# Two transformer blocks in one kernel: half a filling group ahead of the first joint scores, the convolution's projection cut in other pieces, and the first rows in two loads

## The edit

Three places change. In joint attention, four of the filling group's eight steps are run after the heads are turned and before the first scores, and the other four where all eight stood. In the convolution, the first step of out2's tiles 0 and 1 is moved ahead of the first features, the second stays between the two groups of features, and the last two of the four come behind. At the start, the left half of x is loaded in two loads of 256 columns (256 KB each) instead of one; the second is issued behind the first quarter of the weights, and TensorE turns the first 256 columns before it waits for the second load.

```diff
--- before.py
+++ after.py
@@ -418,6 +418,7 @@
         context_loaded = sem("context_loaded")
         ident_loaded = sem("ident_loaded")
         first_gain_loaded = sem("first_gain_loaded")
+        x_first_loaded = sem("x_first_loaded")
         x_left_loaded = sem("x_left_loaded")
         first_quarter_loaded = sem("first_quarter_loaded")
         rope_loaded = sem("rope_loaded")
@@ -760,8 +761,10 @@
                     x_transposes(2, (2, 3), ("down", 0, 0, 1), ("down", 0, 1, 1))
                     ada_turn()
                 else:
+                    pe.wait_ge(x_first_loaded, 16)
+                    x_transposes(0, (0,))
                     pe.wait_ge(x_left_loaded, 16)
-                    x_transposes(0, (0, 1))
+                    x_transposes(0, (1,))
                 turned = [("qT", l, 0, b) for b in range(6)] + [("qT", l, 1, b) for b in range(6)]
                 for c in range(9):
                     turned_token = (lambda k, l=l: emptied("hT", 2 * l, k // 2)) if c == 0 else None
@@ -1074,7 +1077,7 @@
                 else:
                     turn_heads(1, 3, lambda c, t: nk[:, t, c * P:(c + 1) * P], 4, T4, 1, b, GATE_BANKS[2:])
 
-            def attention2(l, filler, per_pair):
+            def attention2(l, filler, per_pair, first=None):
                 U = units_of_block2(l)
                 attention_banks = [ATTENTION_BANKS]
 
@@ -1155,7 +1158,7 @@
                         second(2 * i - 1)
                     if i in late_heads[l]:
                         turn_late_heads(l, *late_heads[l][i])
-                    advance(filler, per_pair if i < PAIRS else 1000)
+                    advance(filler, first if first and i == 0 else per_pair if i < PAIRS else 1000)
                     if i:
                         values(i - 1)
                     ended_in[(2 + l, i)] = ended_in[(2 + l, "at")]
@@ -1214,7 +1217,8 @@
             ended_in[(2, "before")] = ended_in[(2, "at")]
             for j, b in ((1, 0), (1, 1), (0, 0)):
                 turn_joint_heads(j, b, ANY_BANK)
-            attention2(0, filler, 8)
+            advance(filler, 4)
+            attention2(0, filler, 8, 4)
 
             def taps_products(od):
 
@@ -1332,10 +1336,11 @@
             part_of_tiles(("out2", 0, 0), "out2", outs, (2, 3), steps=range(4), among=(6, 7))
             transform(1, 0)
             transform(1, 1)
+            part_of_tiles(("out2", 0, 0), "out2", outs, (0, 1), steps=range(1), among=HYENA_BANKS)
             features_back(0)
-            part_of_tiles(("out2", 0, 0), "out2", outs, (0, 1), steps=range(1), among=HYENA_BANKS)
+            part_of_tiles(("out2", 0, 0), "out2", outs, (0, 1), steps=range(1, 2), among=HYENA_BANKS)
             features_back(1)
-            part_of_tiles(("out2", 0, 0), "out2", outs, (0, 1), steps=range(1, 4), among=HYENA_BANKS)
+            part_of_tiles(("out2", 0, 0), "out2", outs, (0, 1), steps=range(2, 4), among=HYENA_BANKS)
             pe.wait_ge(*low_ready.at("y", 0))
             part_of_tiles(("out2", 0, 0), "out2", outs, (0, 1), steps=range(4, KD), ends=False)
             pe.wait_ge(*low_ready.at("y", 1))
@@ -1456,6 +1461,7 @@
                     for b in range(4):
                         norm_evacuate(0, 0, 0, (b,), due=False)
                         splits.next()
+                    act.wait_ge(x_first_loaded, 16)
                     act.wait_ge(x_left_loaded, 16)
                     act.wait_ge(x_loaded, 16)
                 else:
@@ -1987,6 +1993,7 @@
                     for b in range(4):
                         norm_evacuate(0, 0, 0, (b,), due=False)
                         splits.next()
+                    dve.wait_ge(x_first_loaded, 16)
                     dve.wait_ge(x_left_loaded, 16)
                     dve.wait_ge(x_loaded, 16)
                 norm_finish(2 * l, TILES, None)
@@ -2808,7 +2815,7 @@
         def _(sp):
             x_rows = A["x"][0].rearrange("(t p) n -> p t n", p=P)
             sp.dma_start(ident[:, :], C["ident"]).then_inc(ident_loaded, 16)
-            sp.dma_start(X[:, 0:TILES, 0:512], x_rows[:, :, 0:512]).then_inc(x_left_loaded, 16)
+            sp.dma_start(X[:, 0:TILES, 0:256], x_rows[:, :, 0:256]).then_inc(x_first_loaded, 16)
             masks = [(tri, C["tri"]), (mask_a.rearrange("p g n -> p (g n)"), C["mask_a"]), (mask_b, C["mask_b"]),
                      (mask_c.rearrange("p a n -> p (a n)"), C["mask_c"])]
             assert len(masks) == MASKS, len(masks)
@@ -2853,6 +2860,7 @@
                     dst = raw[:, s, 0:4 * (b - a)].rearrange("p (k n) -> p k n", k=4)
                     if n == 0:
                         sp.dma_start(dst[:, 0:2, :], rows(w[0:2 * P, a:b])).then_inc(first_quarter_loaded, 16)
+                        sp.dma_start(X[:, 0:TILES, 256:512], x_rows[:, :, 256:512]).then_inc(x_left_loaded, 16)
                         sp.dma_start(X[:, 0:TILES, 512:D], x_rows[:, :, 512:D]).then_inc(x_loaded, 16)
                         sp.dma_start(dst[:, 2:4, :], rows(w[2 * P:4 * P, a:b])).then_inc(half_loaded[s], 16)
                         continue
```

## The program it belongs to

```python
D_MODEL = 1024; SEQ = 256; DEPTH = 2; CTX_LEN = 256; GROUP_WIDTH = 512; HEAD_DIM = 64; N_Q_HEADS = 8
...
def hybrid_layer(x, norm_mix, w_in, w_out_a, w_out_b, w_out_c, w_o, norm_mlp, w_up, w_down, pos):
    h = rmsnorm(x, norm_mix)
    proj = h @ w_in
    ...
...
def global_gqa(q, k, v, k_ctx, v_ctx):
    ...
    k_all = jnp.concatenate([k_ctx, k], axis=1)
    v_all = jnp.concatenate([v_ctx, v], axis=1)
    scale = dh ** -0.5
    ...
    def one_block(q_blk):
        sc = jnp.einsum('bqkgd,bnkd->bkgqn', q_blk, k_all).astype(jnp.float32) * scale
        p = jax.nn.softmax(sc, axis=-1).astype(v_all.dtype)
        return jnp.einsum('bkgqn,bnkd->bqkgd', p, v_all)
    ...
...
def bidir_long_conv(z, h_fwd, h_bwd, d_skip):
    ...
    zf = jnp.fft.rfft(z.astype(jnp.float32), n=2 * n, axis=1)
    tf = jnp.fft.rfft(taps, n=2 * n, axis=0)
    y = jnp.fft.irfft(zf * tf[None], n=2 * n, axis=1)[:, :n]
    return (y + z.astype(jnp.float32) * d_skip.astype(jnp.float32)).astype(z.dtype)
...
def hyena_branch(u, conv_w, conv_b, w1, b1, w2, b2, freq, w3, d_skip):
    n = u.shape[1]
    filt = hyena_filters(n, w1, b1, w2, b2, freq, w3)
    uc = centred_depthwise_conv(u, conv_w, conv_b)
    parts = jnp.split(uc, HYENA_ORDER + 1, axis=-1)
    z = parts[0]
    for o in range(HYENA_ORDER):
        z = parts[o + 1] * bidir_long_conv(z, filt[:, o, 0], filt[:, o, 1], d_skip[o])
    return z

def even_mixer(p, p_ctx, ...):
    aq, ak, av, hu, ag, hg = split_cols(p, EVEN_SPLITS)
    ...
    y_a = global_gqa(q, k, v, k_c, v_c)
    y_b = hyena_branch(hu, conv_w, conv_b, w1, b1, w2, b2, freq, w3, d_skip)
    y = jnp.concatenate([y_a * jax.nn.silu(ag), y_b * jax.nn.silu(hg)], axis=-1)
    ...
...
def second_block(x, c, ctx, ...):
    for layer in range(DEPTH):
        ...
        p = jnp.matmul(h, w_in[layer])
        p_ctx = jnp.matmul(h_ctx, w_in[layer])
        ...
        x = x + gate[:, None] * jnp.matmul(y, w_out[layer])
        if need_ctx:
            x_ctx = x_ctx + c_gate * jnp.matmul(y_ctx, w_out[layer])
    return x
```

## Where the time went without the edit

| | |
|---|---|
| Median of 3 runs | 1416.58 us (1414.93 to 1416.75) |
| Profiled execution | 1417.11 us, span 1415.3 us |
| TensorE products (PE) busy | 1393.4 us (98%), 8200 instructions |
| Weight loads (PEld) busy | 1133.2 us (80%) |
| VectorE (DVE) busy | 878.1 us (62%) |
| ScalarE (ACT) busy | 754.9 us (53%) |
| GpSimd (POOL) busy | 126.2 us (9%) |
| Chain that ended last | PE 93%, DVE 4%, DMA 1%, ACT 1%, POOL 1% |
| Granted TensorE clock, mean | 0.998 |
| DMA | 222.24 MB, mean 157 GB/s |

### Profiler output for the unedited kernel

The page is one execution under the profiler, slowest core; times in us unless marked ns, Lnnn a source line. Parts: engine busy times, 40 slices in busy tenths (PEclk is TensorE's granted clock), DMA queues, the critical chain, the costliest instruction groups (busy, mean ns, idle before and its releaser), DMA issues.

```text
span 1415.3 us, 21087 instructions
## 1 busy us (share of the span) xinstructions
PE 1393.4 (98%) x8200; PEld 1133.2 (80%) x8200; DVE 878.1 (62%) x1589; ACT 754.9 (53%) x1252; POOL 126.2 (9%) x138
## 2 busy tenths in 40 slices
PE   7999999999999999999999999999999999999998
PEld 6887777799988788777789988877777757888886
DVE  4555667666544455556866666568654477768665
ACT  5545786455434454578545555344546532453883
POOL 3042000000000000000000000000213242011220
PEclk9999999999999999999999999999999999999999
DMA  9675336697655675433679756435324201174210
GB/s 316 237 162 145 123 120 248 198 259 218 198 189 179 217 248 170 138 111 115 222 219 284 200 180 201 160 115 150 89 50 115 82 30 46 47 229 119 91 31 30
DMA packets 184338, 222.24 MB, mean 157 GB/s; under 512 B 6939, under 2 KB 103765, under 8 KB 184240
## 3 DMA queue, kind: packets, MB, share of 16 engines
q1 hardware_dynamic: 179376, 211.65, 47.6%
q0 software_dynamic: 3824, 9.24, 3.1%
q10 hardware_dynamic: 1040, 0.00, 0.0%
HBM read 217.85 MB, written 3.03 MB: 156 GB/s over the span
## 4 chain that ended last, share of the span: by engine, by line
PE 93%; DVE 4%; DMA 1%; ACT 1%; POOL 1%; issue 1%; SPq 0%; DVEq 0%; ACTq 0%
PE bank L635 25%; PE bank L637 25%; PE bank L636 25%; PE bank L1141 2%; PE bank L1117 2%; PE bank L1104 2%; PE bank L722 1%; PE bank L652 1%; DMA raw<-in_w_up 1%; DVE w_low L1889 1%; PE bank L786 1%; PE bank L872 1%; PE bank L908 1%; PE bank L665 1%; PE bank L1281 1%
## 5 line engine op out<-in xcount | busy, mean ns | idle before, releaser
L1889 DVE TENSOR_TENSOR w_low<-raw,w_high 128x1024 fp32r<-128x1024 f32 x344 | 413.0, 1212 | 283.7 <-ACT w_high L1423 279.2
L1423 ACT ACTIVATE w_high<-raw 128x1024 fp32r<-128x1024 f32 x352 | 365.3, 1047 | 321.4 <-PE bank L637 249.0
L635 PE MATMUL bank<-w_high,acts_r 128*128 128x512 f32 (+1 forms) x848 | 339.0, 400 | 3.3 <-DVE w_low L1889 2.4
L637 PE MATMUL bank<-w_high,acts_r 128*128 128x512 f32 (+1 forms) x848 | 330.0, 389 | 0.0
L636 PE MATMUL bank<-w_low,acts_r 128*128 128x512 f32 (+1 forms) x848 | 329.9, 389 | 0.0
L635 PE MATMUL bank<-acts_r,w_high 128*128 128x256 f32 (+1 forms) x736 | 228.1, 310 | 1.7 <-DVE arena L2361 1.3
L637 PE MATMUL bank<-acts_r,w_low 128*128 128x256 f32 (+1 forms) x736 | 224.1, 304 | 0.0
L636 PE MATMUL bank<-acts_r,w_high 128*128 128x256 f32 (+1 forms) x736 | 223.8, 304 | 0.0
L635 PEld LDWEIGHTS bank<-w_high,acts_r 128*128 128x128 f32 x848 | 159.8, 188 | 48.1 <-issue 9.4
L637 PEld LDWEIGHTS bank<-w_high,acts_r 128*128 128x128 f32 x848 | 159.7, 188 | 36.7
L636 PEld LDWEIGHTS bank<-w_low,acts_r 128*128 128x128 f32 x848 | 159.9, 189 | 32.6 <-issue 0.2
(11 more groups left out here) (322 smaller groups left out, 1610.5 us busy)
## 6 DMA issues: line engine op xcount, KB each, us to landing
raw<-in_w_in SPq DMA_DIRECT2D x69, 1024.0 KB, 5.2
raw<-in_w_up SPq DMA_DIRECT2D x64, 512.0 KB, 6.9
raw<-in_w_down SPq DMA_DIRECT2D x32, 1024.0 KB, 5.0
raw<-in_w_ada SPq DMA_DIRECT2D x24, 1024.0 KB, 7.8
raw<-in_w_in SPq DMA_DIRECT2D x34, 512.0 KB, 5.2
raw<-in_w_o SPq DMA_DIRECT2D x8, 1024.0 KB, 7.8
raw<-in_w_out SPq DMA_DIRECT2D x8, 1024.0 KB, 5.1
raw<-in_w_out_c SPq DMA_DIRECT2D x4, 768.0 KB, 5.1
```

What stands on the lines that cost most here:

```text
L635: mm(o, lh, rh, start=start, stop=False)
L637: return mm(o, ll, rh, start=False, stop=stop)
L1423: run(A_(high, src, ACT.Copy), (high_ready, n + 1))
L1889: run(V.tensor_tensor(low, src, high.bitcast(F32), ALU.subtract), split_done(n))
```

## Timing with the edit

About level: a run takes 0.3% more time than it did.

The changed kernel takes 1421.46 us (median of 10 runs, 1418.19 to 1422.79) against 1416.74 us for the kernel before (10 runs, 1414.93 to 1417.59): a ratio of 1.003 with a 95% interval of 1.0021 to 1.004, so 0.3% slower.

What follows compares the result with a forecast made beforehand. TensorE, busy for 98% of the span, was taken as the bound, so only its waits can be won or lost. Attention +4.8, convolution -1.4 and first rows -0.9 sum to +2.5 us, about 1418.9 us, range 1415.8 to 1421.0.

Steps and rivals of the forecast that it cites:

- this bank and this wait: Joint attention: moved steps need the fourth filling group's bank, emptied at 985.17, so can't start before 985.2; scores after, +0.9 us.
- The second step: Joint attention: VectorE's maxima begin near 990.5, not 985.10; next two banks some 5 us later, about 3.4 us more TensorE waiting.
- the term for the low clock: Joint attention: perhaps half a microsecond more for products at the lower clock, as behind the old gap.
- the attention's part: Joint attention: +4.3 us together, perhaps half a microsecond more for the lower clock; +4.8 us in the sum.
- The term for the start: First rows: first product waits for 256 KB less and half the turning; 1.0 us earlier, partly lost to low clock: -0.9 us.
- The convolution's term: Convolution: the 1.54 us wait before the first features takes one step of two tiles, six products: -1.4 us.

## Looking back

### Why the prediction was right in its mechanism, and where its sizes were off

The prediction was 1418.9 us, with a range of 1415.8 to 1421.0 and the larger chance (0.50) on a difference within 0.2%. The measured median, 1421.46 us, lies 0.5 us above the range, and 4.7 us above the kernel before where +2.5 was forecast: the direction and the mechanism were right, two sizes were wrong, one term was missing, and what came, slower by over 0.2%, had been given 0.42.

The main cause of the loss is that TensorE now waits for PSUM banks (the memory that it writes its products into) that VectorE has not yet emptied: 6.85 us of waits in the stretch from the turned (transposed) heads to the first values of joint attention, 2.84 before, with the lower clock behind them. The first wait is for one bank. The four filling steps (half a group of the input projection's products, there to fill TensorE's gaps) that the change puts between the turned heads and the first scores need the bank of the first filling group, and VectorE empties it only after it has taken the low parts of the turned heads. TensorE waits 3.80 us for it, where the old order had two waits of 1.56 and 1.28 us with the scores between them. With these four steps as the only change the kernel took 1423.96 us, 7.5 more than before; with the rest of the change and without them, 1414.06, 2.4 less than before. With TensorE's order left as changed and VectorE made to empty that bank first, the wait fell to 0.29 us and the stretch from 26.68 to 22.68 us; the kernel took 1414.9 us, but 2.4 us of that gain lie ahead of the stretch and are not the bank's. The prediction named this bank and this wait: right.

The second step, that VectorE would start its maxima some 5 us late and hand over the next two banks late, was also right. It was put at 3.4 us of waiting; the trace has 2.08 + 0.97 = 3.05. With VectorE emptying those two banks in the 5.6 us in which it stood idle ahead of the late scores, both waits vanished, the stretch took 22.48 us and the kernel 1415.61 us. The two experiments together take more from the stretch (4.0 and 4.2 us) than its loss of 6.3: the old order had 2.84 us of waits there as well, and slow products behind them.

The Trainium skill, "Perfetto Trace Analysis", section "Matmuls", says that groups should rotate through different PSUM banks so that the emptying of one overlaps the products of the next. This trace agrees only as far as the emptying engine gets to the bank in time: three banks rotate here, and TensorE still waits 3.80 us for the oldest.

The step that failed in size is the term for the low clock, "perhaps half a microsecond". After the new waits TensorE's granted clock fell to 0.50 twice: 16 products of the stretch ran at 0.55 us or more, 7 before. The first fall, 8 products, stands in place of the old one, which the forecast had counted; the second, 8 products behind the waits of 2.08 and 0.97 us, is what the half microsecond had to pay. At the lower clock products start 0.43 us apart (997.98 to 998.40), at the full one 0.23, so nine more cost 1.8 us; with the four steps as the only change there were 20, 2.6 us more than before. With 4.0 us more of waits that makes 5.8 of the 6.3 us that the attention's part cost in the changed kernel's trace (7.3 in the trace of that part alone), instead of 4.8; the last half microsecond was not traced to a cause. The Trainium skill, "TensorE: Matmul & The Clock Gate", section "HAM oscillation — how this bites in real kernels", tells of waits inside a kernel that bring the clock down, so that the work behind them starts slow as well. The 16 slow products against 7 agree with it, here behind waits of 0.97 to 3.80 us.

The term for the start was mis-sized too, the other way: 0.9 us were forecast and the trace shows 2.3 us at the turned heads. The first product came 1.2 us earlier, near the 1.0 estimated, and the clock came up earlier as well, where the forecast had let it eat a part. The size varies: the thirteenth product started at 13.68 to 14.60 us in the four traces with two loads, at 16.42 and 16.03 in the two with one, so the lead there is 1.4 to 2.7 us. At the turned heads up to 1 us of a lead isn't the start's: the trace with the four steps as the only change, whose start is the old one, led by 1.0 us too.

The convolution's term was exact, 1.4 us forecast and measured: from the first features of its last transform to the turning for the next layer it took 42.71 to 42.73 us in all four traces with the new pieces, and 44.13 in the two without.

A term that wasn't forecast is the low clock at the convolution's sums of squares, untouched by the change: from there to the first features it took 33.0 us after, 31.3 before. It was between 32.8 and 33.0 us in the three traces with the late waits for the two later banks, and between 30.2 and 31.4 in the three without. Whether those waits, 150 us earlier, decide it or chance does, one trace for each kernel can't say: it stays open, and 1.7 us of the profiled difference with it.

In the trace, then, the attention's part was 1.5 us dearer than forecast, the start gave 1.4 us more, and the convolution's low clock added 1.7. That the first two errors nearly cancel is luck, and the net miss is about the size of the term that stays open.

### What to carry to other kernels

Before work is moved into a gap of one engine, look up in the trace what the moved work itself waits for: here the gap ended on VectorE, and the filler's bank was the next thing in VectorE's list, so the gap was lengthened, not filled. Follow the second engine too: an engine that is made to wait for a result (5.6 us here) is late with everything behind it in its list, and moving the emptying of banks ahead of that wait gave back 4.2 us of the stretch without touching TensorE's order. Time edits that are bundled apart: two of three gained 2.4 us together, and the third hid it. Neither new order on VectorE, at 1414.9 and 1415.61 us, beat leaving the third edit out, at 1414.06. And where two kernels differ by a few us, ask the trace where they differ: of 6.6 us gained with one bank emptied first, 2.4 lay in work that the edit does not touch.

### What the runs showed of the hardware that wasn't expected

After the wait of 3.80 us the first products started 0.34, 0.23 and 0.23 us apart (982.96, 983.30, 983.53, 983.76), and only from 984.00 on were they at 0.63 us; with the four moved steps as the only change the very first one behind the same wait was slow (0.80 us at 984.27). The price of the low clock behind a wait is thus not fixed: behind one order of waits, 1.56 and 1.28 us, it was 7 slow products in one trace and 13 in another.

TensorE's clock also fell where no wait is seen: around the convolution's 32 products of a single column TensorE counts as busy for 5.00 of 5.00 us, and the granted clock of those 5 us was 0.72 and of the next 5 us 0.60. It did not always fall there: with the four steps put back and the rest of the change kept it stayed at 1.00 through the same work, and the stretch to the first features took 30.2 us instead of 33.0.

The pace of products is not the same in every execution at one granted clock: in one trace of six, over some 50 us, products of 256 columns started 0.113 us apart and in the others 0.118, all at 1.00. No run here says why.
